# Hybrid decoder trunk: two broadcasts to all partitions made by DMA through a DRAM line in place of TensorE transposes

## What was changed

The eight transposes of rstd become one transpose of its 8 columns to 8 rows of 128, one step of TensorE earlier. ScalarE copies them to SBUF, stores them to a DRAM line of 4 KB on its own DMA queue, does the last three value tiles, waits for the store, and issues a load that reads the line into each of 128 partitions (512 KB). The rows of the maxima, which are there as `peak` on 4 partitions, are stored likewise after ScalarE's logarithms of block 0 (2 KB) and read back to all partitions (256 KB) straight into ml_e; the four transposes are gone, and VectorE's maximum moves from before rg_input(5) to behind the scan of block 0, where it waits for the load. ScalarE's rg_conv(1) moves ahead of the four exponentials of ml_e.

```diff
--- before.py
+++ after.py
@@ -110,6 +110,7 @@
 MD = 8
 
 GD_RAW, GD_LOGS, GD_WEIGHTS, GD_ROWS, GD_MAXIMA, GD_OWN, N_GD = 3, 8, 23, 25, 28, 29, 33
+GD_PEAK = GD_MAXIMA - 1
 
 def bc(ap, n):
 
@@ -335,9 +336,9 @@
         V_BANK = [pA0[:, :], pA1[:, :], pO[:, :], pT[:, :], pC[:, :], pV[:, :], pS[:, 0:HALF], pS[:, HALF:]]
 
 
-        l_prm, l_cst, l_wad, l_gc, l_wg, l_pT, l_xo, l_out, l_row = [sem(n) for n in (
+        l_prm, l_cst, l_wad, l_gc, l_wg, l_pT, l_xo, l_out, l_row, l_line = [sem(n) for n in (
             "params_loaded", "consts_loaded", "rg_weights_loaded", "gate_consts_loaded", "gate_weights_loaded", "p_loaded",
-            "own_x_loaded", "out_saved", "keys_last_row_moved")]
+            "own_x_loaded", "out_saved", "keys_last_row_moved", "lines_moved")]
         l_x = [sem(f"xT_loaded{n}") for n in range(2 * KD)]
         l_xn = [sem(f"x_loaded{i}") for i in range(4)]
         l_main = [sem(f"weights_loaded{i}") for i in range(RING)]
@@ -537,12 +538,8 @@
 
                 pe.wait_ge(l_cst, 16)
                 pe.wait_ge(s_row, 2)
-                for h, bank in enumerate((pT, pC)):
-                    pe.wait_ge(s_vs, 4 + h)
-                    for i in range(4):
-                        b = 4 * h + i
-                        last = tp(bank[:, i * P:(i + 1) * P], rstd[:, b:b + 1].broadcast_to([P, P]), ident)
-                    last.then_inc(s_rp, 1)
+                pe.wait_ge(s_vs, 4)
+                tp(pT[0:NB, 0:P], rstd, ident).then_inc(s_rp, 1)
 
             def own(j):
 
@@ -650,7 +647,6 @@
             def gate_rows():
 
                 pe.wait_ge(s_wg, 2)
-                pe.wait_ge(s_rr, 2)
                 pe.wait_ge(s_vs, 6)
                 for h, bank in enumerate((pC, pV)):
                     for k in range(KD):
@@ -683,14 +679,6 @@
                 pe.wait_ge(s_gd, GD_MAXIMA)
                 mm(pT[:, 384:388], ones[0:ML_H, :], msp[0:ML_H, :], start=True, stop=True)
                 tp(pT[:, 388:392], peak[0:ML_H, :], ident[0:ML_H, 0:ML_H]).then_inc(s_gb, 1)
-
-            def gate_peaks():
-
-                pe.wait_ge(s_gd, GD_OWN)
-                pe.wait_ge(s_ra, 6)
-                for h in range(ML_H):
-                    last = tp(pV[:, h * P:(h + 1) * P], wi[:, ML_H + h:ML_H + h + 1].broadcast_to([P, P]), ident)
-                last.then_inc(s_gb, 1)
 
             def q_transposes():
 
@@ -853,14 +841,13 @@
                         own(OWN_AT[g][i])
 
             phase(1, None, {
-                3: [lambda: rstd_rows()],
+                2: [lambda: rstd_rows()],
                 16: [lambda: gate_rows()],
                 22: [lambda: gate_columns()],
                 28: [lambda: rg_gates(0, [(s_gd, 1)])],
                 31: [lambda: gate_sums()],
                 40: [lambda: gate_maxima()],
                 47: [lambda: gate_spread()],
-                52: [lambda: gate_peaks()],
             })
 
             before = [OWN] + list(range(OWN))
@@ -1005,11 +992,16 @@
                 act.wait_ge(s_mu, b + 1)
                 af(vals[:, b, :], V_BANK[b], ACT.Identity, scale=rstd[:, b:b + 1]).then_inc(s_vs, 1)
 
-            for b in range(NB):
+            for b in range(5):
                 values(b)
-            for h, bank in enumerate((pT, pC)):
-                act.wait_ge(s_rp, h + 1)
-                af(rstd_row[:, half(h)], bank[:, :], ACT.Copy).then_inc(s_rr, 1)
+            act.wait_ge(s_rp, 1)
+            af(gx[0:NB, 0:P], pT[0:NB, 0:P], ACT.Copy).then_inc(s_rr, 1)
+            act.wait_ge(s_rr, 1)
+            act.dma_start(io["rstd"], gx[0:NB, 0:P]).then_inc(l_line, 16)
+            for b in range(5, NB):
+                values(b)
+            act.wait_ge(l_line, 16)
+            act.dma_start(rstd_row[:, :], io["rstd"].rearrange("b t -> (b t)").unsqueeze(0).broadcast_to([P, S])).then_inc(l_line, 16)
             main_hi(*range(KD + 2, KD + 5))
 
             act.wait_ge(s_cl, 6)
@@ -1078,16 +1070,21 @@
             rg_decays(0)
             main_hi(*range(KD + 10, KD + 13))
             rg_logs(0)
+            act.wait_ge(s_gd, GD_PEAK)
+            act.dma_start(io["peak"], peak[0:ML_H, :]).then_inc(l_line, 16)
             rg_roots(0)
             main_hi(KD + 13)
+            act.wait_ge(l_line, 48)
+            act.dma_start(ml_e[:, :, :].rearrange("p h t -> p (h t)"),
+                          io["peak"].rearrange("h t -> (h t)").unsqueeze(0).broadcast_to([P, ML_H * P])).then_inc(l_line, 16)
             act.wait_ge(s_gd, N_GD)
             af(w_inter[:, :], wi[:, 0:ML_H], ACT.Exp)
             af(den_floor[:, :], df[:, :], ACT.Exp)
             af(col_w[:, :, :], lw[:, :, 0:OWN], ACT.Exp).then_inc(s_gc, 1)
+            rg_conv(1)
             act.wait_ge(s_eb, 1)
             for h in range(ML_H):
                 af(ml_e[:, h, :], ml_e[:, h, :], ACT.Exp, bias=lw[:, h, OWN:NB], scale=-1.0).then_inc(s_ea, 1)
-            rg_conv(1)
             main_hi(KD + 14)
             main_hi(KD + 15)
 
@@ -1396,7 +1393,7 @@
             def rg_input(u):
                 c, h = divmod(u, 2)
                 dve.wait_ge(s_mu, NB + u + 1)
-                dve.wait_ge(s_rr, h + 1)
+                dve.wait_ge(l_line, 32)
                 v.tensor_tensor(zx[c][:, half(h)], pA[h][:, :], rstd_row[:, half(h)], ALU.mult).then_inc(s_zx, 1)
 
             def rg_conv(c, h):
@@ -1513,9 +1510,10 @@
                 gate(v.tensor_scalar(df[:, :], df[:, :], -1.0, 88.0, ALU.mult, ALU.min))
                 gate(v.tensor_tensor(earlier, earlier, bc(m, OWN), ALU.subtract))
                 gate(v.tensor_tensor(m, m, t_own, ALU.subtract))
-                dve.wait_ge(s_gb, 2)
-                v.tensor_tensor(ml_e[:, :, :], pV.rearrange("p (h t) -> p h t", t=P), bc(lw[:, :, OWN], P), ALU.max)\
-                    .then_inc(s_eb, 1)
+
+            def gates_bound():
+                dve.wait_ge(l_line, 64)
+                v.tensor_tensor(ml_e[:, :, :], ml_e[:, :, :], bc(lw[:, :, OWN], P), ALU.max).then_inc(s_eb, 1)
 
 
             def col_weights():
@@ -1544,6 +1542,7 @@
             gates_exponents()
             rg_input(5)
             rg_scan(0)
+            gates_bound()
             main_lo(KD + 13)
             rg_input(6)
             rg_conv(1, 0)
@@ -1798,6 +1797,8 @@
               "w_own": [len(OWN_GROUPS), D, HALF], "w_out": [12 * P, D], "w_gate": [D, D], "w_ple": [PLE, D]}
     io = {name: nc.dram_tensor(f"in_{name}", shape, F32, kind="ExternalInput").ap() for name, shape in shapes.items()}
     io["out"] = nc.dram_tensor("out", [P, D], F32, kind="ExternalOutput").ap()
+    io["rstd"] = nc.dram_tensor("rstd_line", [NB, P], F32, kind="Internal").ap()
+    io["peak"] = nc.dram_tensor("peak_line", [ML_H, P], F32, kind="Internal").ap()
     hybrid(nc, io)
     return nc
```

## The program it belongs to

```python
def rmsnorm(x, g):
    y = x32 * lax.rsqrt(jnp.mean(x32 * x32, axis=-1, keepdims=True) + EPS)      # rstd: one number per token
    return (y * g.astype(jnp.float32)).astype(x.dtype)

u = rmsnorm(h, norm_g[l])
z = jnp.einsum('bsd,de->bse', u, w_in[l])
y_rg = rglru(rg_x, ...) * jax.nn.silu(rg_gate)

# mLSTM, one chunk of 128 tokens, 4 heads
D = jnp.where(causal, bcum[..., :, None] - bcum[..., None, :] + it[..., None, :], -jnp.inf)
inter = bcum + m[..., None]
m_t = jnp.maximum(inter, jnp.max(D, axis=-1))                                   # running maximum, 128 per head
sc = jnp.einsum('bhtd,bhsd->bhts', qt, kt) * jnp.exp(D - m_t[..., None])
```

## The kernel as it stood

| | kernel before |
|---|---|
| median of three runs | 361.54 us |
| profiled execution, its own time | 362.0 us |
| its span on core 3, the slowest (cores 355.6 to 359.8) | 359.8 us |
| busy share of the span: TensorE, VectorE, ScalarE, GpSimd | 98%, 57%, 55%, 26% |
| chain that ended last: PE, DMA, ACT, DVE | 90%, 5%, 2%, 2% |
| TensorE's waits in all, five groups of them | 4.7 us |
| mean share of the DMA engines 58 to 62 us, 102 to 106 us | 0.40, 0.01 |
| rg_input(0) starts; rg_input(1); TensorE's first step of unit 2 | 60.31; 67.79; 71.25 us |
| ScalarE's last logarithm of block 0 (L1058) | starts 98.72, takes 0.72 us |
| TensorE's first step of group 2 | 110.33 us |

### One profiled run, no edit

The page is one execution under the profiler, slowest core; times in us unless marked ns, Lnnn a source line. Parts: engine busy times, 40 slices in busy tenths (PEclk is TensorE's granted clock), DMA queues, the critical chain, the costliest instruction groups (busy, mean ns, idle before and its releaser), DMA issues.

```text
span 359.8 us, 4811 instructions; the slowest of 8 cores (355.6 to 359.8 us)
## 1 busy us (share of the span) xinstructions
PE 351.1 (98%) x1754; PEld 274.6 (76%) x1754; DVE 205.3 (57%) x381; ACT 199.1 (55%) x348; POOL 93.2 (26%) x94
## 2 busy tenths in 40 slices
PE   8999999999999999999899999999999998999995
PEld 3888888587787888788687888788888764667885
DVE  2744425664778336736760367712226698777876
ACT  3656763317845763597414845215117687667674
POOL 0000165940000350000000009964681000312550
PEclk9999999999999999999999999999999999999999
DMA  6999973421111232006200008331453896164851
GB/s 162 327 337 278 321 234 117 120 60 58 29 31 58 62 91 83 1 2 161 73 2 0 2 0 230 101 93 52 118 131 66 268 269 205 49 200 147 257 183 58
DMA packets 24390, 45.28 MB, mean 126 GB/s; under 512 B 2864, under 2 KB 3760, under 8 KB 24368
## 3 DMA queue, kind: packets, MB, share of 16 engines
q1 hardware_dynamic: 23664, 44.30, 41.6%
q10 hardware_dynamic: 704, 0.69, 0.6%
HBM read 44.38 MB, written 0.52 MB: 125 GB/s over the span
## 4 chain that ended last, share of the span: by engine, by line
PE 90%; DMA 5%; ACT 2%; DVE 2%; issue 1%; SPq 0%; ACTq 0%
PE pA L506 18%; PE pA L508 17%; PE pA L507 17%; PE pO L506 2%; PE pO L508 2%; PE pO L507 2%; PE pO L772 2%; PE pS L648 2%; DMA main_raw<-in_w_out 2%; DMA main_raw<-in_w_all 2%; PE pCV L809 2%; DMA xraw<-in_xT 2%; PE pT L755 2%; PE pS L736 2%; PE pCV L506 1%; PE pCV L508 1%
## 5 line engine op out<-in xcount | busy, mean ns | idle before, releaser
L506 PE MATMUL pA<-main_h,xh 128*128 128x512 f32 x188 | 77.2, 410 | 1.5 <-DVE main_l L1341 1.5
L508 PE MATMUL pA<-main_h,xl 128*128 128x512 f32 x188 | 73.6, 391 | 0.0
L507 PE MATMUL pA<-main_l,xh 128*128 128x512 f32 x188 | 73.4, 390 | 0.0
L1341 DVE TENSOR_TENSOR main_l<-main_raw,main_h 128x512 fp32r<-128x512 f32 x82 | 59.3, 759 | 21.4 <-ACT main_h L971 21.2
L489 POOL CAST own_h<-own_raw 128x512 fp32r<-128x512 f32 x40 | 27.6, 691 | 147.4 <-DMA own_raw<-in_w_own 93.3
L491 POOL TENSOR_TENSOR own_l<-own_raw,own_h 128x512 fp32r<-128x512 f32 x40 | 54.3, 1357 | 3.2
L971 ACT ACTIVATE main_h<-main_raw 128x512 fp32r<-128x512 f32 x79 | 45.9, 624 | 11.1 <-DMA main_raw<-in_w_all 10.3
L506 PEld LDWEIGHTS pA<-main_h,xh 128*128 128x128 f32 x188 | 35.3, 188 | 10.7 <-DVE main_l L1341 3.8
L508 PEld LDWEIGHTS pA<-main_h,xl 128*128 128x128 f32 x188 | 35.3, 188 | 7.8
L507 PEld LDWEIGHTS pA<-main_l,xh 128*128 128x128 f32 x188 | 35.4, 188 | 6.0
L506 PE MATMUL pA<-xh,main_h 128*128 128x512 f32 x64 | 25.7, 402 | 0.0
(11 more groups left out here) (359 smaller groups left out, 715.4 us busy)
## 6 DMA issues: line engine op xcount, KB each, us to landing
main_raw<-in_w_all SPq DMA_DIRECT2D x40, 256.0 KB, 5.4
own_raw<-in_w_own SPq DMA_DIRECT2D x36, 256.0 KB, 2.7
main_raw<-in_w_out SPq DMA_DIRECT2D x24, 256.0 KB, 5.4
xraw<-in_xT SPq DMA_DIRECT2D x16, 256.0 KB, 7.5
xn<-in_x SPq DMA_DIRECT2D x8, 512.0 KB, 8.4
main_raw<-in_w_own SPq DMA_DIRECT2D x12, 256.0 KB, 5.0
late_raw<-in_w_gate SPq DMA_DIRECT2D x10, 256.0 KB, 6.2
main_raw<-in_w_gate SPq DMA_DIRECT2D x6, 256.0 KB, 9.0
```

What stands on the lines that cost most here:

```text
L506: mm(bank, st_h, mv_h, start=first, stop=False)
L507: mm(bank, st_h, mv_l, start=False, stop=False)
L508: return mm(bank, st_l, mv_h, start=False, stop=last)
L1341: v.tensor_tensor(main_l[i][:, :], main_raw[i][:, :], main_h[i][:, :], ALU.subtract).then_inc(s_msp, 1)
```

## Forecast, written ahead of the run

TensorE was taken to bound the kernel where the change acts; 0.8 + 0.4 - 0.1 = 1.1 us saved, all on the path that sets the end, gave 360.5 us, range 359.6 to 362.1.

## On the chip

Run time stayed within half a per cent, down by 0.47%.

The changed kernel takes 359.87 us (median of 8 runs, 359.41 to 360.97), the kernel before 361.67 us in the same comparison (8 runs). The ratio is 0.9953, with a 95% interval of 0.9937 to 0.997: 1.7 us less, between 1.1 and 2.3. A second comparison gave 0.9959 (0.994 to 0.9977). In some executions several cores ran at a lower granted clock and took some per cent longer; ratios and averaged spans leave those executions out.

What follows compares the result with a forecast made beforehand.

Steps and rivals of the forecast that it cites:

- TensorE bounds the kernel there and time taken out of its stream counts in full: TensorE, busy without a gap from 50 to 118 us: what leaves its stream counts fully unless something it needs comes later.
- 0.8 us for rstd's transposes, 0.4 us for the maxima's, 0.1 us back for the small one: 1.1 us: TensorE's stream: eight transposes of rstd hold the next step 0.8 us, four of the maxima 0.4; one small adds 0.1.
- The time: Whole kernel: 360.5 us, range 359.6 to 362.1; chance 0.42 faster by over 0.3%, 0.42 within 0.3%, 0.16 slower.
- rstd's rows arrive by 62 and the delay is hidden: Before rg_input(0): rows land by 62, at worst 66; TensorE needs it only at 71.25, hiding some 2 us of delay.
- The maxima's load takes 2.7 us more and lands near 105: Block 0: store leaves at 99.4, lands by about 102, 256 KB load lands near 105; VectorE's scan ends near 105.6.
- The tight place is the convolution ahead of rg_gates(1): VectorE's convolution ended 0.4 us ahead of rg_gates(1); a maxima landing over a microsecond later turns the gain into a wait.
- The rival: Maxima's load takes 8.4 us, lands near 110.4, convolution ends 3.3 us late: about 363.7 us; slower by over 0.3%: 0.16.

## Afterwards

### Why the prediction was right, and which of its terms were off

The main cause of the measured gain is that TensorE, which works without a gap from 50 to 118 us, no longer does the twelve 128x128 fp32 transposes and does one small one instead: the stretch from its first step of the RG-LRU's input units to the second block's gate products fell from 62.10 to 60.88 us on every core, 1.22 us. With the twelve transposes put back as idle work, and the transfers and the new order of VectorE and ScalarE kept, the stretch was 62.25 us and the kernel 0.9992 of before; with four times as many it was 66.20 us and the kernel 5.2 us slower than the changed one, so a microsecond added to this stretch is a microsecond at the end. For the gain, the way from the second block's gate products to the last instruction was as long after as before (244.28 and 244.34 us in the mean of the cores).

- *TensorE bounds the kernel there and time taken out of its stream counts in full.* Right for the change as a whole. TensorE's busy share is 98% before and after: 1.22 us is 0.3% of the kernel, too little to show there. By the Trainium skill (Perfetto Trace Analysis, Identifying the Most-Contended Engine) matmul busy share is no good measure of how close a kernel is to roofline; no run here measures that distance. For rstd's part alone it is less sure: with only rstd's rows sent by DMA the stretch was 0.75 us shorter, but the span averaged over cores and executions 0.38 us (estimated standard error 0.12); with only the maxima's rows it was 0.48 and 0.57 us (0.15). Why the first gave less at the end is not shown.
- *0.8 us for rstd's transposes, 0.4 us for the maxima's, 0.1 us back for the small one: 1.1 us.* Right in kind, slightly small. With rstd alone changed the stretch was 0.75 us shorter, with the maxima alone 0.48 us, with both 1.22 us. The sum had counted from the first transpose to the next matmul (0.79 us) and left out that the matmul after that one also comes late, 0.31 us behind instead of 0.23, after each block. Counted over two matmuls on core 5, from the last one ahead of a block, the eight cost 54.52 - 53.19 - 2 x 0.23 = 0.87 us, the four 101.33 - 100.43 - 0.46 = 0.44, and the small one that came in 53.95 - 53.39 - 0.46 = 0.10: 0.87 + 0.44 - 0.10 = 1.21 us.
- *The time.* 360.5 us was forecast and 359.87 measured, inside the range of 359.6 to 362.1 near its lower end. The comparison gives 1.7 us less, with 1.1 to 2.3 as its interval; 1.22 us is shown by the stretch. A second comparison gave 1.5 us, with an interval (0.8 to 2.2) that holds 1.22, and its medians lie 1.1 us apart. Spans averaged over all cores of its executions fell by 1.50 us, with an estimated standard error of 0.14. So half a microsecond of the first comparison, and 0.28 us by the averaged spans, is not explained. The stretches behind the change scatter by more than that from core to core in both kernels (43.92 to 45.38 us before, 43.93 to 45.10 after, between the third and fourth block's gate products), so scatter is the likelier reading, not a proven one.
- *rstd's rows arrive by 62 and the delay is hidden.* Right, with a little less room: the load was complete at 59.2 to 62.9 us, 3.7 to 6.7 us after its issue, on five of the eight cores after 62. On core 5 the 4 KB store was waited for until 56.80, 2.6 us after its issue, VectorE used the rows at 62.77, 6.0 us after the load's issue, and TensorE, which needs the result only for unit 2 of the input (at 70.35 us), did not wait.
- *The maxima's load takes 2.7 us more and lands near 105.* The landing was in time, but not by that working. The forecast was made on core 3. There the store was issued at 97.91 us and not at 99.4: all work was 0.8 us earlier by then, and the issue did not wait for ScalarE's last logarithm, which began in the same moment. The load was issued 1.48 us after the store, on every core, where 2.7 us were allowed. The load itself took 4.1 us on core 3 and 3.4 to 4.9 us on the eight cores, not the 2.7 us of a weight load of the same size. Two errors on one side and one on the other made a landing at 103.49 us for a forecast near 105, and VectorE asked at 104.91; on the core with the least room 0.6 us were left. By the fit in the Trainium skill (DMA: Bandwidth & Descriptors, Anatomy of one DMA), about 2.0 us and the bytes at 436 GB/s, the load would take an estimated 2.6 us; the fit is for DMAs issued by GpSimd, this one is issued by ScalarE, and this case measured 3.4 to 4.9 us, and the measurement decides.
- *The tight place is the convolution ahead of rg_gates(1), and a landing a microsecond later turns the gain into a wait.* The danger was real, the place was not the one named. In the changed kernel the convolution of block 1 ended 1.25 us before the gate products on core 5 (111.21 and 112.46 us), where the kernel before had 0.44 us. With the maximum moved back to its old place, VectorE stood 2.9 to 3.6 us waiting for the load and TensorE's stretch grew to 61.92 to 62.62 us: the gain was gone. But TensorE stood at the last of its eight input units, whose bank VectorE's multiplication by rstd had not yet emptied (0.74 to 1.42 us on the eight cores), and not at the gate products, which began with the first half of the convolution while the second still ran. So the move of that maximum behind the scan is what keeps the gain; with it left in place, the transfer cost as much as the transposes.
- *The rival: the second load takes 8.4 us and the kernel 363.7 us.* Did not happen: the load took 3.4 to 4.9 us. The DMA engines had little else to do then (share from 102 to 106 us on core 5 0.00 before and 0.23 after).

### What to carry to other kernels

On an engine without gaps, price a small job by the distance between the regular instructions around it, from the last one ahead of it to the second one behind, and check the price on a stretch between two landmarks of that engine: here it repeats to 0.02 us on eight cores where whole times scatter by more than a microsecond. A broadcast by DMA is free for TensorE only if each consumer in program order asks later than issue plus landing, here 3.4 to 4.9 us for 256 KB (up to 5.3 in a second profile) and 3.7 to 6.7 us for 512 KB beside other loads; what decides is where the consumer stands in its own engine's order, so move that first.

### What the runs showed of the hardware that was not expected

VectorE's five subtractions for weight chunks after the first convolution took 3.09 us on all eight cores before, and 3.09, 3.50, 4.60 or up to 5.70 us after. The busy times of the stretches on core 5 (engine, busy time and count of instructions; clock, DMA share, GB/s), before and then after:

```profile
71.70:74.80 3.10, 3.10 (x15) 2.58 (x14) 3.10 (x6) 0.16 (x1) 0.00 (x0) 1.00 0.27 85
```

```profile
72.80:78.40 5.60, 5.60 (x30) 4.72 (x29) 5.60 (x7) 0.10 (x1) 3.69 (x4) 1.00 0.34 94
```

```profile
72.76 5.70 DVE L1338 TENSOR_TENSOR main_l<-main_raw,main_h 128x512 fp32r<-128x512 f32 x5
78.39 0.69 DVE L1397 TENSOR_TENSOR zx<-pA,rstd_row 128x512 f32<-128x512 f32 x1
```

GpSimd was idle beside them before (0.00 us, on all eight cores) and works 3.69 us beside them on core 5 after. The other cores of the changed kernel fall in line: with 0 to 0.22 us of GpSimd's work during the five subtractions they took 3.09 us, with 1.25 and 1.52 us 3.50, with 2.61 and 3.29 us 4.60. The Trainium skill (SBUF — State Buffer, SBUF: two separate sides) describes a port pair that VectorE's operations with two SBUF inputs and GpSimd's take in turn, each for a whole instruction; the eight cores agree with that. What put GpSimd's work there is known in part. With only rstd's rows sent by DMA the subtractions took 3.50 to 5.72 us on six of the eight cores, with only the maxima's rows 3.09 us on all. But with both transfers and the twelve transposes put back as idle work they also took 3.09 us on all eight, so the 512 KB load alone is not enough; that it pushes GpSimd's weight chunks later (DMA share from 58 to 62 us 0.48 before, 0.81 after, core 5) is argued. TensorE did not wait for it in the changed kernel: VectorE had stood 2.96 to 3.44 us before rg_input(2) on each core before, and on three of the eight that slack is gone.
